# Router of a 16-pair mixture of experts: the pairs' row table alone ahead of the first gather, the other tables beside the first products

### Which function is being tuned?

```
grp_w, grp = top_k(softmax(xf @ w_rg + b_rg), 1)
in_grp = the 8 logits of that group;  top_v, top_i = top_k(in_grp, 2)
comb = grp_w * softmax(top_v);  expert_id = grp * 8 + top_i
order = argsort(expert_id)          # rows of one expert lie together, in blocks
hid = silu(xblk @ w_gate[e]) * (xblk @ w_up[e]);  yb = hid @ w_down[e]
y = segment_sum(yb * weight, token);  h = h + gt2 * y;  out = rmsnorm(h, norm_final_g)
```

### What does the change do?

A table for the 16 pairs alone is made first: `at_rank` (rank equal to 0 to 63) against `at_expert` (the expert's column, even and odd halves), 16 small products into `ps[:, 2]`. VectorE then writes `slots[:, 0:16]`. The counts of overflow, block numbers, `at_place`, `at_block`, `at_entry`, `row_at`, the weights and `w_part` come after it on VectorE; `tokens(0)`, the copy of the first half of `xgT`, stands in the middle of them. TensorE makes the full tables after the gate product of block 0 and the table of weights inside its up product. ScalarE's stream is as before:

```diff
+        at_rank = rb("hidden", "at_rank", [P, 2 * NT, HALF], BF16, over=0)
+        at_expert = rb("rows", "at_expert", [P, 2 * NT, 2, 2 * NPAIR], BF16, over=0)
...
                 TT(ohb[:, :, :], oh[:, 0, :, :], oh[:, 1, :, :], ALU.add).then_inc(r_oh, 1)
...
+                oh_half = oh[:, :, :, :].rearrange("p j i (o h) -> p (j i) h o", h=2)
+                TS(at_expert[:, :, :, 0:NPAIR], oh_half, C("place"), None, ALU.mult).then_inc(r_ex, 1)
+                for j in range(2):
+                    TT(at_expert[:, NT * j:NT * j + NT, :, NPAIR:], oh_half[:, NT * j:NT * j + NT, :, :],
+                       C("tile_down")[:, 0:NT].unsqueeze(2).unsqueeze(3).to_broadcast([P, NT, 2, NPAIR]), ALU.mult)\
+                        .then_inc(r_ex, 1)
+                dve.wait_ge(r_rk, 1)
+                link(TT(t64[:, :, :, :], oh[:, :, :, :],
+                        over_both(ps[:, 1, 0:NT * E].rearrange("p (i n) -> p i n", i=NT)), ALU.mult))
+                link(dve.tensor_reduce(R_, t64[:, :, :, :], AX, ALU.add))
+                TT(at_rank[:, :, :], C("iota")[:, 0:HALF]..., rx[:, :, :]..., ALU.is_equal).then_inc(r_ra, 1)
+                link(dve.tensor_copy(cnt[:, :], ps[:, 1, NT * E:NT * E + E]))
+                link(TS(M_, R_, float(HALF), None, ALU.is_ge))
+                dve.wait_ge(r_pt, 1)
+                link(TS(hi[:, 0:NPAIR], ps[:, 2, NPAIR:2 * NPAIR], -float(P), float(T), ALU.mult, ALU.add))
+                dve.tensor_tensor(slots[:, 0:NPAIR], hi[:, 0:NPAIR], ps[:, 2, 0:NPAIR], ALU.add).then_inc(r_sl, 1)
                 TT(e2[:, :], m12[:, 1, :], m12[:, 0, :], ALU.subtract).then_inc(r_b, 1)
...
                 link(dve.tensor_reduce(kx[:, :, :].rearrange("p j i -> p (j i)"), kst[:, :, :], AX, ALU.add))
+                tokens(0)
+                link(TS(E_, pick[:, :, :], -1.0, float(E), ALU.mult, ALU.add))
+                link(dve.tensor_reduce(Q_, oh[:, :, :, 1::2], AX, ALU.add))
+                link(TT(O_, E_, Q_, ALU.subtract))
+                link(TS(O_, O_, 0.5, None, ALU.mult))
                 link(dve.scalar_tensor_tensor(X_, K_, -float(HALF), R_, ALU.mult, ALU.add))
...
-                dve.wait_ge(r_tab, 1)
-                link(TS(hi[:, :], ps[:, 2, NBLK:2 * NBLK], -float(P), float(T), ALU.mult, ALU.add))
-                dve.tensor_tensor(slots[:, :], hi[:, :], ps[:, 2, 0:NBLK], ALU.add).then_inc(r_sl, 1)
...
                 dve.tensor_copy(w_part[:, 2, :, :], w_blk[:, :, :]).then_inc(r_wp, 1)
+                dve.wait_ge(r_tab, 1)
+                link(TS(hi[:, :], ps[:, 2, NBLK:2 * NBLK], -float(P), float(T), ALU.mult, ALU.add))
+                link(dve.tensor_tensor(slots[:, NPAIR:NBLK], hi[:, NPAIR:NBLK], ps[:, 2, NPAIR:NBLK], ALU.add))
...
-                tokens(0)
...
+                pe.wait_ge(r_ex, 3)
+                pe.wait_ge(r_ra, 1)
                 for n in range(2 * NT):
+                    for half in range(2):
+                        ins = pe.matmul(ps[HALF * half:HALF * half + HALF, 2, 0:2 * NPAIR], at_rank[:, n, :],
+                                        at_expert[:, n, half, :], start=(n == 0), stop=(n == 2 * NT - 1))
+                ins.then_inc(r_pt, 1)
...
                     for k in range(KD):
+                        if (kind, b, k) == ("u", 0, 4):
+                            weight_table()
...
                     product("g", b)
                     if b == 0:
-                        pe.wait_ge(r_wp, 1)
-                        for m in range(3):
...
-                        ins.then_inc(r_wt, 1)
+                        tables()
```

More of the change, by code:

```diff
@@ L1896, in build @@
                  "turned": zrT[:, 10:12, :].rearrange("p a n -> p (a n)"),
-                 "low": cst[:, spent:spent + 2 * P], "high": cst[:, spent + 3 * P:spent + 2 * EH]}
+                 "weights": wr_area[:, :], "low": cst[:, spent:spent + 2 * P], "high": cst[:, spent + 3 * P:spent + 2 * EH]}
         used = dict.fromkeys(areas, 0)
@@ L1920, in build @@
         hi = rb("rows", "hi", [P, NBLK])
-        at_block = rb("turned", "at_block", [P, 2 * NT, 2, NBLK], BF16)
+        at_block = rb("weights", "at_block", [P, 2 * NT, 2, NBLK], BF16)
         lg = rb("turned", "lg", [P, NT, NG + E])
@@ L1925, in build @@
         ohb = rb("turned", "ohb", [P, NT, E], BF16)
-        rank = rb("turned", "rank", [P, NT, E])
-        cnt, nov, ovi, ovs = (rb("turned", n, [P, E]) for n in ("cnt", "nov", "ovi", "ovs"))
+        cnt, nov, ovs = (rb("turned", n, [P, E]) for n in ("cnt", "nov", "ovs"))
+        ovi = rb("weights", "ovi", [P, E])
         kst = rb("turned", "kst", [P, 2 * NT, NS])
@@ L1938, in build @@
         nst = rb("low", "nst", [P, E, NS])
-        hi2 = rb("low", "hi2", [P, NBLK])
+        hi2 = rb("weights", "hi2", [P, NBLK])
         r_a, r_b, r_e, r_oh, r_rk, r_dve, r_at, r_tab, r_sl, r_ov, r_row = (
             sem(f"r_{n}") for n in "a b e oh rk dve at tab sl ov row".split())
+        r_ex, r_ra, r_pt = (sem(f"r_{n}") for n in ("ex", "ra", "pt"))
         xg = zrT[:, 12:14, :].rearrange("p a n -> p (a n)")
@@ L2390, in _ @@
                 R_, E_, S_, K_, M_, B_, X_, O_, Q_ = (v[:, :, :] for v in (rx, ex, sx, kx, mx_, bx, px, ox, qx))
-                TT(e2[:, :], m12[:, 1, :], m12[:, 0, :], ALU.subtract).then_inc(r_b, 1)
[L2394 to L2401, removed]
+                oh_half = oh[:, :, :, :].rearrange("p j i (o h) -> p (j i) h o", h=2)
[8 more added lines that the diff above has]
+                link(dve.tensor_reduce(R_, t64[:, :, :, :], AX, ALU.add))
+                TT(at_rank[:, :, :], C("iota")[:, 0:HALF].unsqueeze(1).to_broadcast([P, 2 * NT, HALF]),
+                   rx[:, :, :].rearrange("p j i -> p (j i)").unsqueeze(2).to_broadcast([P, 2 * NT, HALF]), ALU.is_equal)\
+                    .then_inc(r_ra, 1)
+                link(dve.tensor_copy(cnt[:, :], ps[:, 1, NT * E:NT * E + E]))
[3 more added lines that the diff above has]
+                dve.tensor_tensor(slots[:, 0:NPAIR], hi[:, 0:NPAIR], ps[:, 2, 0:NPAIR], ALU.add).then_inc(r_sl, 1)
+                TT(e2[:, :], m12[:, 1, :], m12[:, 0, :], ALU.subtract).then_inc(r_b, 1)
                 link(TT(nst[:, :, :], cnt[:, :].unsqueeze(2).to_broadcast([P, E, NS]),
@@ L2406, in _ @@
                 link(TT(ovs[:, :], ovi[:, :], nov[:, :], ALU.subtract))
-                link(TT(t64[:, :, :, :], oh[:, :, :, :], over_both(rank[:, :, :]), ALU.mult))
-                link(dve.tensor_reduce(R_, t64[:, :, :, :], AX, ALU.add))
                 for j in range(2):
@@ L2411, in _ @@
                 link(dve.tensor_reduce(S_, t64[:, :, :, :], AX, ALU.add))
-                link(TS(M_, R_, float(HALF), None, ALU.is_ge))
                 link(TT(kst[:, :, :], rx[:, :, :].rearrange("p j i -> p (j i)").unsqueeze(2).to_broadcast([P, 2 * NT, NS]),
@@ L2415, in _, with tokens @@
                 link(dve.tensor_reduce(kx[:, :, :].rearrange("p j i -> p (j i)"), kst[:, :, :], AX, ALU.add))
+                def tokens(b):
+                    dve.wait_ge(e_xT, b + 1)
+                    if b == 0:
+                        dve.tensor_copy(xgT[:, 0:4, :], ps[:, 4, :].rearrange("p (k t) -> p k t", k=4)).then_inc(e_xe, 1)
+                        return
+                    dve.wait_ge(e_u, b)
+                    dve.tensor_copy(xgT, ps[:, 4:6, :].rearrange("p b (k t) -> p (b k) t", k=4))\
+                        .then_inc(e_xe, 1)
+                tokens(0)
[3 more added lines that the diff above has]
+                link(TS(O_, O_, 0.5, None, ALU.mult))
                 link(dve.scalar_tensor_tensor(X_, K_, -float(HALF), R_, ALU.mult, ALU.add))
@@ L2468, in _ @@
                 dve.tensor_copy(w_part[:, 2, :, :], w_blk[:, :, :]).then_inc(r_wp, 1)
[L2470 to L2477, removed]
+                dve.wait_ge(r_tab, 1)
+                link(TS(hi[:, :], ps[:, 2, NBLK:2 * NBLK], -float(P), float(T), ALU.mult, ALU.add))
+                link(dve.tensor_tensor(slots[:, NPAIR:NBLK], hi[:, NPAIR:NBLK], ps[:, 2, NPAIR:NBLK], ALU.add))
+                link(dve.scalar_tensor_tensor(tok_at[:, :], hi[:, :], -float(T), ps[:, 2, 0:NBLK], ALU.add, ALU.add))
+                dve.wait_ge(r_ent, 1)
+                link(TS(hi2[:, :], ps[:, 3, 0:NBLK], -float(P), 2.0 * T, ALU.mult, ALU.add))
+                dve.tensor_tensor(y_at[:, :], hi2[:, :], ps[:, 2, 0:NBLK], ALU.add).then_inc(r_ya, 1)
                 def gated(b):
@@ L2517, in added @@
                         dve.tensor_tensor(h[:, i, cols], h[:, i, cols], ps[:, sum_bank(n), :], ALU.add).then_inc(c_add, 1)
-                tokens(0)
                 dve.wait_ge(r_wt, 1)
-                dve.tensor_copy(w_at[:, :], ps[:, 3, 2 * NBLK:3 * NBLK]).then_inc(e_wat, 1)
+                dve.tensor_copy(w_at[:, :], ps[:, 7, 0:NBLK]).then_inc(e_wat, 1)
                 f_link = Chain(dve, f_dve)
@@ L2717, in _, with tables, weight_table @@
                 ins.then_inc(r_rk, 1)
-                pe.wait_ge(r_at, 3)
+                pe.wait_ge(r_ex, 3)
+                pe.wait_ge(r_ra, 1)
```

(30 more changed lines are left out.)

### What does the profiler show before the change?

One profiled execution on the slowest core, in us unless ns is written; L12 is line 12 of the kernel. 1 busy time (PEld: TensorE's weight loads), 2 busy tenths in 40 slices (PEclk: granted clock), 3 DMA queues, 4 the chain that ended last, 5 costly groups with the idle time before them and its releaser, 6 DMA issues.

```text
span 1162.5 us, 13892 instructions
## 1 busy us (share of the span) xinstructions
PE 1064.9 (92%) x5547; PEld 512.2 (44%) x5547; DVE 474.9 (41%) x831; ACT 203.0 (17%) x444; POOL 161.3 (14%) x225
## 2 busy tenths in 40 slices
PE   5999999999998898998999859999999989989796
PEld 4443344455445565776444524443333333333332
DVE  4663446563082653457424451122222313212165
ACT  4011114332102564232101200000000000000003
POOL 4100001141200444212000010100000000000321
PEclk8999999999999999999999979999999989999999
DMA  9933427324936300100874489999999999999993
GB/s 351 385 108 109 162 92 283 116 90 154 253 107 157 109 1 23 44 3 2 339 278 184 161 320 402 426 429 425 429 425 427 427 428 426 426 427 426 426 401 128
DMA packets 73377, 299.62 MB, mean 258 GB/s; under 512 B 21422, under 2 KB 27920, under 8 KB 60384
## 3 DMA queue, kind: packets, MB, share of 16 engines
q1 hardware_dynamic: 59776, 278.00, 60.7%
q0 software_dynamic: 6912, 15.46, 3.5%
q10 hardware_dynamic: 6624, 5.26, 1.5%
HBM read 288.13 MB, written 17.84 MB: 263 GB/s over the span
## 4 chain that ended last, share of the span: by engine, by line
PE 43%; DMA 4%; DVE 2%; issue 2%; ACT 1%; SPq 0%; POOLq 0%; ACTq 0%; DVEq 0%
PE ps L2776 18%; PE ps L2802 9%; PE ps L2693 5%; PE ps L2754 5%; DMA ring<-in_moe_w_down_dram 3%; PE ps L2644 3%; PE ps L2737 1%; PE ps L2786 1%; ACT hdT L2268 1%; PE ps L2660 1%; PE ps L2875 1%; DMA zrT<-u_dram,slots 0%; DVE mg L2601 0%; PE ps L2672 0%; PE ps L2632 0%
## 5 line engine op out<-in xcount | busy, mean ns | idle before, releaser
L2776 PE MATMUL ps<-ring,zrT 128*64 128x512 f32 x624 | 189.6, 608 | 14.8 <-issue 13.9
L1058 PE MATMUL ps<-ring,uT 128*128 128x512 f32 x384 | 169.9, 597 | 0.6 <-PE ps L976 0.6
L2776 PEld LDWEIGHTS ps<-ring,zrT 128*64 128x64 f32 x624 | 60.5, 140 | 135.8 <-issue 135.8
L1047 PE MATMUL ps<-uT,ring 128*128 128x512 f32 x256 | 116.2, 611 | 2.0 <-DVE uT L709 1.4
L2802 PE MATMUL ps<-ring,hdT 128*64 128x512 f32 x336 | 99.2, 594 | 12.7 <-ACT hdT L2268 11.4
L1058 PEld LDWEIGHTS ps<-ring,uT 128*128 128x128 f32 x384 | 71.4, 190 | 86.8 <-issue 86.3
L2484 DVE TENSOR_TENSOR cst<-cst,ps 128x512 f32<-128x512 f32 x16 | 11.0, 688 | 167.5 <-PE ps L2776 167.5
L1047 PEld LDWEIGHTS ps<-uT,ring 128*128 128x128 f32 x256 | 49.0, 195 | 66.1 <-issue 64.8
L2517 DVE TENSOR_TENSOR h<-h,ps 128x512 f32<-128x512 f32 x64 | 44.0, 688 | 61.3 <-PE ps L2754 60.6
L2496 DVE TENSOR_TENSOR zrT<-ps,mod 128x512 f32<-128x512 f32 x32 | 22.1, 692 | 99.2 <-PE ps L2802 99.2
L2802 PEld LDWEIGHTS ps<-ring,hdT 128*64 128x64 f32 x336 | 33.2, 137 | 65.6 <-issue 65.6
(11 more groups left out here) (446 smaller groups left out, 1447.7 us busy)
## 6 DMA issues: line engine op xcount, KB each, us to landing
ring<-in_moe_w_gate_dram SPq DMA_DIRECT2D x19, 2048.0 KB, 34.4
ring<-in_moe_w_up_dram SPq DMA_DIRECT2D x18, 2048.0 KB, 35.2
ring<-in_moe_w_down_dram SPq DMA_DIRECT2D x18, 2048.0 KB, 35.4
ring<-in_w_in_dram SPq DMA_DIRECT2D x8, 2048.0 KB, 12.5
ring<-in_w_ada_dram SPq DMA_DIRECT2D x8, 2048.0 KB, 8.6
ring<-in_w_ada_dram SPq DMA_DIRECT2D x16, 512.0 KB, 13.4
zrT<-in_moe_w_gate_dram SPq DMA_DIRECT2D x4, 2048.0 KB, 35.8
zrT<-in_moe_w_up_dram SPq DMA_DIRECT2D x3, 2048.0 KB, 38.5
```

Source lines behind the costliest of these rows:

```text
L1047: ins = pe.matmul(ps[:, n % 4, :], slot(name, KD, w)[:, k, c0:c0 + P], uT[:, k, :], start=(k == 0), stop=(k == KD - 1))
L1058: ins = pe.matmul(ps[:, n % 4, :], uT[:, k, P * i:P * i + P], w, start=(k == 0), stop=(k == KD - 1))
L2776: ins = pe.matmul(ps[HALF * r:HALF * r + HALF, "gu".index(kind), :], xgT[:, k, HALF * r:HALF * r + HALF], w[r][:, k, :], start=(k == 0), s ...
```

### How fast was the old version?

| | |
|---|---|
| median of 3 runs | 1168.78 us (1166.61 to 1171.31) |
| profiled execution, its own time / span | 1164.38 / 1162.5 us |
| busy, share of the span | PE 92%, PEld 44%, DVE 41%, ACT 17%, POOL 14% |
| chain that ended last | PE 43%, DMA 4%, DVE 2%, issue 2%, ACT 1% |
| moved by DMA in the six slices from 581 us on (29.1 us each) | 278, 184, 161, 320, 402, 426 GB/s |
| moved by DMA in the 12 slices after those | 425 to 429 GB/s |
| queue of the weights (q1) | 278.00 MB, 60.7% of 16 engines' span |

### What was expected?

Prediction: VectorE bounds the stretch from one-hots to first gate product; about 5 us later start, 0.3 us tables and 1.5 us clock make 6.8 us, carried to the end by the weights' stream: 1175.5 us, likely 1170 to 1180.

### Did it help?

Change in run time: +0.99%.

The changed kernel takes 1177.57 us, the median of four runs (1173.95 to 1179.41), against 1168.86 us; the ratio is 1.0099, 95% interval 1.0073 to 1.0126. It is slower by about 1%. The profiled execution took 1173.95 us with a span of 1172.0.

The account below looks back on a forecast made before the run.

Parts of the forecast that it names:

- the tables: Addition to the delay of block 0's first products for making tables: 0.3 us.
- the moved work is on the path: On VectorE behind tokens(0), which waits for the gather: 10.8 us of moved work, so the weights end near 695.
- the gather would land 3 us earlier: First token gather: starts 4.3 us earlier, near 676.5, meets weights in transfer, lands about 3 us earlier, near 682.3.
- the clock costs 1.5 us: TensorE's first products: the clock falls to 0.50 while TensorE idles, adding 1.5 us.
- The sum: Block 0's gate product: second half about 5 us later, plus 0.3 us tables and 1.5 us clock: 6.8 us.
- the weights' stream hands the delay on to the end: Weights' transfers, full from then on, wait for slots the first products free and carry the 6.8 us to the end.

### Why the direction was right, and which term was too small

All times here count from the router's one-hots, VectorE's choices of expert, which are written at 669.30 us in the trace before and at 666.91 us in the trace after.

The main cause of the slowdown is one wait. ScalarE's copy of the second half of block 0's turned tokens waits for the last part of the expert weights. The change put the making of these weights behind VectorE's own copy of the tokens, which waits for the gather. The copy by ScalarE went from 17.3 to 29.4 us, TensorE stopped in the middle of the first gate product, and the up product of block 0 ended 11.5 us later. With this one wait put on the last read of the copy's target instead, the ratio fell from 1.0099 to 1.0022, and the up product ended 9.0 us earlier, 1.2 of them because the gather landed that much sooner in that execution. With VectorE's token copy moved behind the weights, and the wait left as it was, the ratio was 1.0026.

The prediction had this mechanism and the direction, and its sum was too small: 6.8 us, where the traces showed 11.5 at the end of block 0's up product. Of the 4.7 us between them the gather is 2.7, the clock 1.7, and the tables 0.4.

**That the moved work is on the path: right.** The prediction gave 10.8 us from the end of VectorE's token copy to the weights, from rows of the trace before; it was 10.8 (685.46 to 696.25 us).

**That the gather would land 3 us earlier: wrong, and this is the step that failed.** It started 4.2 us earlier, as said, but took 8.46 us instead of 4.47, and landed only 0.2 us earlier. The prediction saw that weights would be on their way, but no row gave it the price, and it took the loss for a third of what it was: 2 MB had been asked for 2 us ahead of the gather. The landing of the last tokens written to DRAM, at 672.22 us, released both that request (672.23) and the clearing of the gather's buffer (672.27), so that an earlier table of rows could not put the gather ahead of it. With this request held back until the gather had landed, the gather took 4.1 us, in two kernels. The weights' transfer took 10.2 us from 672.23, to about 682.4, and the gather landed at 682.65: they ended together. The 10.2 us stand in the list of transfers of after (size, then us from request to landing):

```profile
mg<-in_moe_w_up_dram SPq DMA_DIRECT2D x1, 2048.0 KB, 10.2
```

The Trainium skill, DMA: Bandwidth & Descriptors, section "SWDGE vs HWDGE vs iDMA", says that an engine of the DMA goes round between the queues that GpSimd and SyncE feed. The trace agrees so far as the two ended within 0.3 us of each other: the gather did not go first, and behind the whole of the weights it would have landed near 686.5 (an estimate, 682.4 and 4.1 us).

**That the clock costs 1.5 us: too small.** TensorE had no work from 675.0 to 682.7 us, and the granted clock was 0.50 (1.2 GHz) from 678 on. The eight transposes ran at it and took 0.8 us more. After the wait for ScalarE's copy it was 0.50 again, until about 701.5 us, and the second half of the gate product took 5.93 us instead of 3.54: 2.4 us. Together that is 3.2 us. With the copy early and eleven instead of three warm products (products that nobody needs, to keep TensorE at work) in the first gap, the gate product was back at 7.09 us and the ratio at 0.9996, against 1.0022 without them. The Trainium skill, TensorE: Matmul & The Clock Gate, section "What's actually happening", says that the slow clock is the state at rest and that activity lifts it; the rows agree, 0.50 after each of the two waits. What the clock costs while the copy's wait is in place was not run by itself.

**The sum.** The prediction had the second half of the gate product start 5 us later, and added 1.5 and 0.3 for clock and tables: 6.8. It started 8.4 us later (the gather accounts for 2.7 of the missing 3.4, the slow transposes for the rest) and ran 2.4 us longer. Another 0.7 us followed, of tables that now stand between the gate and the up product and of the up product's split in two: 11.5. By the ratio the kernel became about 11.6 us slower, by the medians 8.7.

**That the weights' stream hands the delay on to the end: right.** The up product of block 0 ended 11.5 us later and the span 11.9 us later. The transfers had moved 4.3 MB less in the first 45 us, 10.1 us at their later 425 GB/s.

**What became of the gain that the earlier slots could have given.** The slots, the row numbers by which the gather fetches tokens, were written 3.6 us after the one-hots instead of 10.4. Then the write of the tokens to DRAM and the clearing behind it set the gather's start, and the weights in flight its end. With the wait mended, seven warm products, and the 2 MB held back, the up product ended 3.7 us earlier than before the change, and the kernel was 0.2% faster (0.9982, interval 0.9964 to 0.9999). While the gather was alone the transfers moved 69 GB/s, and over the first 45 us only 0.4 MB more than before the change: holding weights back took from the stream about what the earlier products gave it. Whether a way exists to have both was not tried, nor whether the clearing could stand ahead of its wait for the tokens' write.

### What carries over to other kernels?

When work is moved behind a wait, look for every consumer of its semaphore, on the streams that the diff leaves alone too: a wait that came for free, because its signal used to come first, becomes the path. Give such a consumer the signal of what it really needs. Where a stream of transfers sets the end, price an early start by the bytes moved up to a fixed point, and look at what is already asked for when a small transfer is to go earlier, and whether the same event releases both.

### What did the runs show of the hardware that was not expected?

- A gather of 128 rows of 4 KB took 4.1 us from its start to its landing with no other large transfer in the way, 4.5 us where only the last 2 us of a 2 MB transfer overlapped it (the kernel before), and 7.2 to 8.5 us where 2 MB of weights had been asked for 2 us before. The transfer engines' share was 0.12 in 680 to 682 us of the changed kernel, while the gather had still not landed.
- The transposes of a 128x1024 tile took 1.17 us where the granted clock was 1.00 and 1.97 us where it was 0.50.
